# Fifteen places in the engines' lists, in the layers and in the second mixer

**Profiler page.** One profiled execution on the slowest core, in us unless ns is written; L12 is line 12 of the kernel. 1 busy time (PEld: TensorE's weight loads), 2 busy tenths in 40 slices (PEclk: granted clock), 3 DMA queues, 4 the chain that ended last, 5 costly groups with the idle time before them and its releaser, 6 DMA issues. The chain is left out here.

```text
span 2483.3 us, 33397 instructions
## 1 busy us (share of the span) xinstructions
PE 2398.9 (97%) x12826; PEld 1608.1 (65%) x12827; DVE 1224.9 (49%) x2124; ACT 833.6 (34%) x1376; POOL 39.2 (2%) x70
## 2 busy tenths in 40 slices
PE   8999999999999999999999999999999999999997
PEld 6789898888888999888887896333333333333332
DVE  6556856764764785775556677222222222211222
ACT  5345555544543555453445454000000000000001
POOL 0000000000000000000000000000000000000000
PEclk9999999999999999999999999999999999999999
DMA  9664445775665444576452249999999999999997
GB/s 354 234 220 145 150 140 180 272 259 175 233 227 184 151 147 136 198 250 230 154 164 70 87 136 352 418 410 428 429 428 400 427 411 429 428 429 428 429 429 323
DMA packets 114853, 688.50 MB, mean 277 GB/s; under 512 B 20881, under 2 KB 22321, under 8 KB 89425
## 3 DMA queue, kind: packets, MB, share of 16 engines
q1 hardware_dynamic: 106704, 655.95, 68.2%
q0 software_dynamic: 8032, 30.96, 3.6%
q10 hardware_dynamic: 2, 0.01, 0.0%
HBM read 684.75 MB, written 2.12 MB: 277 GB/s over the span
## 5 line engine op out<-in xcount | busy, mean ns | idle before, releaser
L2826 PE MATMUL ps<-following_second,con_all_whole 128*64 128x512 f32 x1584 | 353.6, 595 | 20.3 <-DMA following_second<-in_w_lin 19.8
L2826 PE MATMUL ps<-opening_second,con_all_whole 128*64 128x512 f32 x1488 | 337.1, 598 | 19.5 <-DMA opening_second<-in_w_lin 16.3
L2826 PEld LDWEIGHTS ps<-following_second,con_all_whole 128*64 128x64 f32 x1584 | 109.4, 137 | 239.6 <-issue 198.0
L2826 PEld LDWEIGHTS ps<-opening_second,con_all_whole 128*64 128x64 f32 x1488 | 104.5, 137 | 231.7 <-issue 183.2
L305 PE MATMUL ps<-hi_gu_first,h_hi_first 128*128 128x512 f32 x616 | 244.9, 398 | 0.9 <-DVE lo_gu_first L420 0.9
L305 PE MATMUL ps<-h_hi_first,w_hi_first 128*128 128x256 f32 x832 | 242.1, 291 | 1.0 <-DVE h_lo_first L260 1.0
L307 PE MATMUL ps<-hi_gu_first,h_lo_first 128*128 128x512 f32 x616 | 240.2, 390 | 0.0
L306 PE MATMUL ps<-lo_gu_first,h_hi_first 128*128 128x512 f32 x616 | 240.0, 390 | 0.0
L306 PE MATMUL ps<-h_lo_first,w_hi_first 128*128 128x256 f32 x832 | 235.7, 283 | 0.0
L307 PE MATMUL ps<-h_hi_first,w_lo_first 128*128 128x256 f32 x832 | 235.5, 283 | 0.0
L420 DVE TENSOR_TENSOR lo_gu_first<-raw_gu_first,hi_gu_first 128x1024 fp32r<-128x1024 f32 x182 | 212.7, 1222 | 29.2 <-ACT hi_gu_first L415 29.2
(11 more groups left out here) (566 smaller groups left out, 4115.9 us busy)
## 6 DMA issues: line engine op xcount, KB each, us to landing
following_second<-in_w_down SPq DMA_DIRECT2D x63, 2048.0 KB, 21.3
opening_second<-in_w_gate SPq DMA_DIRECT2D x58, 2048.0 KB, 23.5
raw_gu_first<-in_ffn_wgu SPq DMA_DIRECT2D x154, 512.0 KB, 4.9
raw_first<-in_w_mix SPq DMA_DIRECT2D x138, 512.0 KB, 3.3
opening_second<-in_w_lin SPq DMA_DIRECT2D x32, 2048.0 KB, 23.3
following_second<-in_w_lin SPq DMA_DIRECT2D x31, 2048.0 KB, 24.3
raw_d_first<-in_ffn_wd SPq DMA_DIRECT2D x60, 512.0 KB, 5.6
opening_second<-in_w_mix SPq DMA_DIRECT2D x55, 512.0 KB, 3.3
```

What stands on the lines that cost most here:

```text
L2826: mm = nc.tensor.matmul(dst[side(half), :], lhs(k), w[:, k % 4, half * HALF:(half + 1) * HALF], start=(bias is None and k == 0), stop=(k = ...
```

**Old kernel.**

- time, median of 3: 2485.98 us
- profiled execution: 2485.17 us, span 2483.3 us
- TensorE busy: 2398.9 us, 97%
- VectorE busy: 1224.9 us, 49%
- ScalarE busy: 833.6 us, 34%
- DMA: 688.5 MB, mean 277 GB/s

**Reference program.**

```python
for l in range(DEPTH):                     # DEPTH = 2
    x = x + 0.5 * _swiglu(_rmsnorm(x, ffn1_norm[l]), ...)      # FFN, width 2816
    h = _rmsnorm(x, mix_norm[l])
    z = h @ w_in[l]                        # conv, short conv, two attentions, gates
    ...
    q = _rmsnorm(a_q.reshape(...), swa_q_norm[l])              # the factors of q and k
    ...
    merged = (g[:, :, 0] * p_conf + g[:, :, 1] * p_sc
              + g[:, :, 2] * p_swa + g[:, :, 3] * p_fox)
    x = x + merged @ w_out[l]
    x = x + 0.5 * _swiglu(_rmsnorm(x, ffn2_norm[l]), ...)
# second block
h = _rmsnorm_2(x, g_mix_pre) * (1 + sc_m) + sh_m
o_na = _neighbourhood_attention(...)       # 8 heads, with a bias table
o_ml = _mlstm_branch(...)                  # rope on q and k, gates, chunks
merged = sigmoid(gate_na) * (o_na @ w_branch_na) + sigmoid(gate_ml) * (o_ml @ w_branch_ml)
x = x + gt_m * _rmsnorm_2(merged @ w_out, g_mix_post)
x = x + gt_f * _rmsnorm_2(_moe_ffn(h2, ...), g_ffn_post)       # 4 of 32 experts per token
```

**Change tried.** Items change places in the lists; nothing else is computed.

- First FFN: the squares of tile 0 behind the tile's halves; two filler matmuls in place of four.
- All other FFNs: the fourth coming lower unit is always made in the FFN's own list. Behind another FFN the residual stands ahead of the third coming lower unit; at a mixer's end all own lower units come first, then two coming ones, two residual parts, the third unit, the rest. ScalarE's coming units stand behind its own.
- Mixer: `spread` and `scale_qk` one unit later, `forget_out` too; for even attention units `act_exp` behind `act_turned`.
- Second mixer: TensorE's waits for rope are split and sit later, with the token tiles of the first value units in another order; from `ML_FIRST` on `lower(c + 2)` stands behind the first half's mLSTM work; in the merge it stands ahead of the products; factor rows and the bias table are sent later.

```diff
@@ -59,7 +59,7 @@
 ALPHA = 1.702
 LIMIT = 7.0
 WARM, WARM_CHOICE = 3, 1
-FFN_WARM, MIX_WARM, CLOSE_WARM = 4, 6, 7
+FFN_WARM, MIX_WARM, CLOSE_WARM = 2, 6, 7
 ABSENT, CHOSEN = -3.0e38, 3.0e38
 NT2 = 2 * T
 ROW_FFN, ROW_MIX, ROW_SHIFT, ROW_OUT = range(4)
@@ -631,12 +631,18 @@
             act.wait_ge(s["cond_in"], s.at("cond_in", 16))
             nc.scalar.activation(B.c_rows[0:1], B.c_rows[0:1], ACT.Silu).then_inc(s["silu"], 1)
             act.wait_ge(s["vec_in"], s.at("vec_in", 16))
-        x_there(act, 0)
-        square_sums(nc, s, B, x[:, 0, :], 0, 1)
+        def first_squares():
+            x_there(act, 0)
+            square_sums(nc, s, B, x[:, 0, :], 0, 1)
+
+        if before:
+            first_squares()
         for k in range(KD):
             tile_halves_act(act, nc, s, x_bank, gain, B.h_hi, 0, k)
             if not before and k % 2:
                 upper_unit(act, "gu", 0, k // 2)
+        if not before:
+            first_squares()
 
         def second_squares():
             act.wait_ge(s["squared"], s.at("squared", 1))
@@ -700,8 +706,7 @@
         if before:
             for k in range(4, KD):
                 tile_halves_dve(dve, nc, s, x_bank, gain, B.h_hi, B.h_lo, 0, k)
-            if behind_ffn:
-                lower_unit(dve, "gu", 0, 3)
+            lower_unit(dve, "gu", 0, 3)
             rstd_dve(dve, nc, s, B, slice(0, TC), TC)
             for k in range(KD):
                 tile_halves_dve(dve, nc, s, x_bank, gain, B.h_hi, B.h_lo, 1, k)
@@ -751,10 +756,11 @@
             dve.wait_ge(s["masked"], s.at("masked", 4))
             dve.wait_ge(s["nsink_ready"], s.at("nsink_ready", 1))
         if after:
-            for q in range(3):
-                after.lower_first(dve, q)
+            after.lower_first(dve, 0)
+            after.lower_first(dve, 1)
             add_x(dve, 0, 0)
             add_x(dve, 0, 1)
+            after.lower_first(dve, 2)
             add_x(dve, 1, 0)
             after.halves_first(dve)
             add_x(dve, 1, 1)
@@ -1128,7 +1134,7 @@
                 turn_values()
             if c == 16:
                 turn_forget()
-            if c == 18:
+            if c == 19:
                 spread()
             if c == 35:
                 conv_mean()
@@ -1239,10 +1245,12 @@
             if c == 20:
                 act.wait_ge(s["ff_in2"], s.at("ff_in2", 1))
                 nc.scalar.activation(B.ffn_, B.ffe, ACT.Ln).then_inc(s["ff_ln"], 1)
-            if j is not None and j < n_units:
+            if j is not None and j < n_units and j % 2:
                 att.act_exp(act, j)
             if j is not None and 2 <= j < n_units + 2:
                 att.act_turned(act, j - 2)
+            if j is not None and j < n_units and j % 2 == 0:
+                att.act_exp(act, j)
             if j is not None and j >= 3:
                 att.act_out(act, j - 3)
             if c == 38:
@@ -1264,9 +1272,8 @@
             merged_half(k)
         for c in range(N_MERGE + SPLIT, N_MIX):
             upper(c)
-            if c > N_MERGE + SPLIT + 1:
-                after.upper_first(act, c - N_MERGE - SPLIT - 2)
-        after.upper_first(act, 3)
+        for q in range(4):
+            after.upper_first(act, q)
 
     def on_dve(dve, after):
         ch = Chain(dve, s["chain"], s.at("chain", 0))
@@ -1431,8 +1438,9 @@
                 forget_in()
             if c == 19:
                 forget_middle()
+            if c == 20:
                 scale_qk()
-            if c == 21:
+            if c == 22:
                 forget_out()
             if TAPS_END < c <= TAPS_END + SC_K + 2:
                 short_conv(c - TAPS_END - 1)
@@ -1473,17 +1481,17 @@
                                 ALU.subtract).then_inc(s["m_lo"], 1)
         for c in range(N_MERGE + SPLIT, N_MIX):
             lower(c)
-            if c > N_MERGE + SPLIT + 1:
-                after.lower_first(dve, c - N_MERGE - SPLIT - 2)
-        after.lower_first(dve, 3)
 
         def add_x(t, half):
             dve.wait_ge(s["acc_done"], s.at("acc_done", 2 * t + half + 1))
             part = B.x[:, t, half * HALF:(half + 1) * HALF]
             nc.vector.tensor_tensor(part, part, acc[t][half], ALU.add).then_inc(s["x_done"], 1)
 
+        after.lower_first(dve, 0)
+        after.lower_first(dve, 1)
         add_x(0, 0)
         add_x(0, 1)
+        after.lower_first(dve, 2)
         add_x(1, 0)
         after.halves_first(dve)
         add_x(1, 1)
@@ -2027,10 +2035,11 @@
             pool.wait_ge(s["gains_copied"], 1)
             pool.dma_start(B.d_gain, B.gain_t).then_inc(s["gains_out"], 16)
             pool.wait_ge(s["gains_out"], 16)
-            pool.wait_ge(s["prod"], 1)
-            for row, dst in ((ROW_MIX, B.row_mix), (ROW_OUT, B.row_out)):
+            for n, (row, dst) in enumerate(((ROW_MIX, B.row_mix), (ROW_OUT, B.row_out))):
+                pool.wait_ge(s["prod"], 2 * n + 1)
                 pool.dma_start(dst, bass.AP(tensor=B.d_gain.tensor, offset=row * D, ap=[[0, P], [1, D]])).then_inc(s["rows_in"], 16)
             for n, row in enumerate((ROW_FFN, ROW_SHIFT)):
+                pool.wait_ge(s["prod"], 2 * n + 5)
                 for half in range(2):
                     pool.dma_start(B.half_rows[half * SLOTS:(half + 1) * SLOTS, n, :],
                                    bass.AP(tensor=B.d_gain.tensor, offset=row * D + half * HALF, ap=[[0, SLOTS], [1, HALF]])).then_inc(s["rows_in"], 16)
@@ -2059,7 +2068,7 @@
                     load(c)
                 if c == 2:
                     sp.wait_ge(s["cleared"], 1)
-                if c == N_MERGE2:
+                if c == N_MERGE2 + 2:
                     sp.wait_ge(s["out_copied"], n_near // 2)
                     sp.wait_ge(s["decay_out"], 3)
                     sp.wait_ge(s["prod"], 1)
@@ -2083,12 +2092,14 @@
                 if half == 0:
                     pe.wait_ge(s["lo"], c + 1)
                 if kind == "v":
-                    if half == 0 and which[1] == 0:
+                    if c == V_NEAR and half == 0:
+                        pe.wait_ge(s["rope_done"], 1)
+                    if c == V_NEAR and half == 1 or c == V_ML and half == 0:
                         pe.wait_ge(s["out"], outs_before(c))
-                        pe.wait_ge(s["rope_done"], 2 if c == V_NEAR else 4)
-                        if c == V_ML:
-                            pe.wait_ge(s["g_in"], 1)
-                    for t in (2 * half, 2 * half + 1):
+                    if c == V_ML and half == 1:
+                        pe.wait_ge(s["rope_done"], 3)
+                        pe.wait_ge(s["g_in"], 1)
+                    for t in ((2, 3, 0, 1) if c == V_NEAR else (0, 1, 2, 3))[2 * half:2 * half + 2]:
                         for j in range(2):
                             k = 2 * which[1] + j
                             w, tok = slice(j * HALF, (j + 1) * HALF), slice(t * P, (t + 1) * P)
@@ -2536,7 +2547,8 @@
                 early = NEAR_SLOTS.get((c, 0), 0) % 2 == 1 and NEAR_SLOTS[c, 0] < n_near
                 if early:
                     att.dve_max(dve, ch, NEAR_SLOTS[c, 0])
-                lower(c + 2)
+                if c < ML_FIRST:
+                    lower(c + 2)
                 if c in (1, 2):
                     halves(KD + 4 * (c - 1), 4)
                 if c == 4:
@@ -2559,6 +2571,8 @@
                             lstm.dve_max(dve, ml)
                         if 1 <= ml < n_ml + 1:
                             lstm.dve_gate(dve, ch, ml - 1)
+                    if half == 0 and c >= ML_FIRST:
+                        lower(c + 2)
                 if c == GATES_AT + 1:
                     gates_in()
                 if c == GATES_AT + 3:
@@ -2584,13 +2598,13 @@
                                                 ALU.subtract).then_inc(s["ml_lo"], 1)
 
             for c in range(KD):
+                lower(N_IN2 + c + 2)
                 dve.wait_ge(s["prod"], c + 1)
                 dve.wait_ge(s["g_sig"], c + 1)
                 both = ps[:, 4 + c % 4, :].rearrange("p (b t) -> p b t", t=T)
                 ch.link(nc.vector.tensor_tensor(B.mtmp, both, B.gates[:, c:c + KD + 1:KD, :], ALU.mult))
                 nc.vector.tensor_tensor(B.msum[:, c, :], B.mtmp[:, 0, :], B.mtmp[:, 1, :], ALU.add).then_inc(s["merged"], 1)
                 dve.wait_ge(s["merged"], c + 1)
-                lower(N_IN2 + c + 2)
                 if c >= 1:
                     dve.wait_ge(s["m_hi"], c)
                     nc.vector.tensor_tensor(B.h_lo[:, c - 1, 0:T], B.msum[:, c - 1, :], B.h_hi[:, c - 1, 0:T].bitcast(F32),

```

**Outcome.** The kernel now needs 0.69% less time.

2467.22 us, the median of 4 runs (2466.96 to 2469.15), against 2486.51 us (4 runs, 2485.02 to 2487.41): a ratio of 0.9931, 95% interval 0.9919 to 0.9943, so 14 to 20 us less, 0.7%. The forecast was 2478.0 us with a range that ended at 2471.5: right in direction, and less than half of the gain. The profiled execution of after took 2469.15 us and is the slowest of its four, and the one with the lowest mean granted clock (0.996; the others have 0.998 and 0.999): the clock fell for 3.4 us at 26 us and again, for 6.8 us, at 1999 us.

What follows compares the result with a forecast made beforehand. TensorE was taken to bound the kernel where the change acts. Waits removed summed to 9 us, plus 1 us of clock given back, less 2 us of new waits: 8 us won, 2478.0 us, between 2471.5 and 2484.0.

Steps and rivals of the forecast that it cites:

- the bound: Where the change acts, TensorE bounds the kernel, busy for 97% of the span.
- an earlier end passes through: Behind 1480 us: the expert stream starts when the second mixer ends, so an earlier end moves it whole.
- the list of waits: What TensorE waited for up to 1480 us: about 27 us, 6.4 us of it the first landing of the input.
- the mLSTM term: Second mixer, later lower half behind the mLSTM work: about 1 us of the 2.3 us on std and var goes.
- The rope term: Second mixer, rope waits: most of 1.3 us goes, entered in the sum as 1.1 us.
- the ends of stages: Own halves first at the second mixer stage's end, 1.6 us on w_lo; residual ahead of third coming half, 0.6 us.
- the spread of the factors: Spread one unit later, behind the copy of the values it waits for: nearly all of 3.2 us goes.
- two fillers: Two of four fillers go, 2.4 us, of which 1.5 us counted: VectorE is 95% busy from 25 to 50 us.
- new waits: Waits added by later halves and later exponentials: put at 2 us.
- the clock: Dips to 0.93 and 0.96 in two 25 us stretches cost some 2.7 us; 1 us counted as given back.
- The slower case: Even attention units' exponentials hold the next transpose 0.4 us in 32 units: about 13 us lost against 8 won, 2491 us.

**Why the kernel got faster by more than twice what was forecast.**

**The main cause.** TensorE sets the time up to the experts, and it stood waiting for items that VectorE had queued behind other work. The moves in the second block's mixer took most of that away: alone, on the kernel before, they took 9.5 us off (ratio 0.996, 0.9946 to 0.9974), and TensorE's starts moved by 8.8 us at just the places that changed. The order at the ends of the layers' stages took 5.9 us off alone (0.9968 to 0.9988). The moves inside the layers' mixers took 2.8 us off alone (0.9978 to 0.9997), of which the trace shows no net wait. Those three make 18.2 us; the change as a whole measured 14 to 20 us, 19.3 by medians.

**Right: the bound, and that an earlier end passes through.** The prediction read the gain from TensorE's waits, and held that the experts' stream starts with the end of the second mixer. At the first output unit TensorE was 15.8 us ahead, and at the end of the trace 16.0 us.

**Wrong: the list of waits was cut at 1480 us.** The prediction took everything behind 1480 us for the experts' stream, but the second mixer's last matmuls on TensorE run from 1502 to 1525 us. Behind the cut stood waits on w_lo of 0.7 and 1.8 us; with the matmuls around them they were worth 2.8 us, and the sum held 0. They came from a chain: the factor rows and the bias table were sent as the merge began, ScalarE waited 8.0 us for weight units there, VectorE waited for ScalarE, TensorE for VectorE. With the rows and the table alone sent early again, TensorE's starts fell back by 1.4 us of the 2.8 us (0.4 us of it a wait under a name); with VectorE's lower unit of the merge alone put back behind the products, by 0.1 us. So the later sending takes all of it by itself, and the lower unit's place takes about half; no run put both back together.

**Wrong: the mLSTM term was halved without a reason.** The sum counted 1 us of 2.3 us on std and var. A third wait of the same group, 1.4 us on another tile, was left out. With VectorE's lower units alone put back ahead of the mLSTM work all of it came back: 3.4 us in the starts of the matmuls, 2470.30 against 2467.22 us by medians of two sessions. There VectorE had idled for 4.2 us on a weight unit that nobody needed yet, with the scores behind it. The rope term was 1.1 us and came to 2.4 us: besides the 1.3 us wait under a name, the first value unit had 0.7 us that the profile gives to "issue".

**Wrong: the ends of stages, 2.2 us, came to 4.6 us.** Only one of the two mixers' ends was counted, and only half of the 1.1 us on x. With the end's order alone changed, the starts moved by 1.2, 1.3 and 2.0 us; the waits at the mixers' ends differ by about 1 us between executions, so this is no finer than that.

**Wrong the other way: 3.2 us for the spread of the factors came to about nothing.** The two waits of 1.6 us are gone from their line. With the moves inside the layers' mixers alone, TensorE's starts gained 2.8 us at the first mixer's spread and gave back 2.3 us within 25 us, 0.9 us of it as waits on w_lo; in the second layer's mixer they lost 0.2 us in sum. VectorE was busy for 28.06 of 30 us there. I read this as a wait on a full engine, which moves and does not go. The prediction had put 2 us aside for new waits, which is why its sum did not suffer as much.

**Wrong: 1.5 us for two fillers came to about nothing.** TensorE reached the second group of gate-up units at 25.2 to 25.4 us with two fillers and, in the traces whose first FFN is untouched, at 25.3 to 25.9 us with four. It waits there for VectorE's lo, up to 1.25 us with either number: VectorE sets that point. This the prediction had seen, and it counted too little of it.

**Undersized: the clock.** The prediction read a loss of 2.7 us from two dips and counted 1 us as given back. In the trace before, the granted clock is 0.66 over two stretches of 5 us, which is 3.4 us each at 1.2 instead of 2.4 GHz:

```profile
880.00:885.00 5.00, 4.62 (x25) 4.43 (x26) 4.90 (x15) 1.63 (x3) 0.00 (x0) 0.66 0.49 172
1047.00:1052.00 5.00, 4.50 (x13) 3.55 (x14) 4.00 (x5) 0.58 (x2) 0.00 (x0) 0.66 0.71 231
```

Each comes right behind a wait of TensorE, of 1.6 and 1.3 us, and each costs 1.6 us. The Trainium skill, TensorE: Matmul & The Clock Gate, section Part 1, says that the throttled clock is the default state and activity releases it; its section Terms puts the cost at the throttled time times the lost share, which for 3.4 us at half would be 1.7 us, an estimate; the trace agrees, with 1.6 us. Which wait a fall follows changes from execution to execution. Two more such falls stand in the experts' stream of that trace, at 1574 and 2018 us. Against the trace with the second mixer's moves alone, which has none there, they cost 1.7 and 1.6 us, and the end does not make it good.

Runs of one kernel differ by their mean granted clock, and their times with it: before, six runs at 0.998 took 2480.8 to 2484.1 us and six at 0.994 or 0.995 took 2487.0 to 2488.4 us. At the same 0.998 the median is 2481.7 us before and 2467.2 us after (two runs): 14.5 us, which is what the waits come to within about 1 us (2.4 + 3.5 + 2.8 + 4.6 = 13.3 us). So some 14 us of the 19.3 are waits. The rest fits the clock: its mean has a median of 0.996 over 26 later runs of before and of 0.998 over the four runs of after, and within before the runs at 0.998 are 3.0 us shorter by medians than those at 0.996. That after has fewer falls because fewer long waits are left for one to follow is argued, not shown: the experts' stream, whose code the change leaves alone, has falls too, and the four runs behind the 2486.51 us have no clock on record. Against the 2484.3 us that the 26 later runs have as their median, the 2467.22 us are 17 us less.

**Smaller points.** The list of waits up to 1480 us adds up to 26 us, where the prediction had about 27, and the two falls before 1480 us lose 3.2 us, not 2.7, since the second reaches into the next 25 us. The slower case, in which the later exponentials hold the turning of the probabilities in 32 units, did not come: TensorE's waits on pp went from 1.1 to 1.4 us.

**Open.** Of the moves inside the layers' mixers, the 0.7 to 5.5 us of the interval beside the zero net wait of the trace: at 0.998 its six runs have a median of 2480.9 us against 2481.7, so the clock can account for some 2 of the 2.8 us by which the medians differ, but no run separates the parts. Which of the three moves there (spread, scaling, exponentials) does what was not tried, nor were the fillers alone.

**What to carry to other kernels.**

Take the list of what the bounding engine waits for over the whole stretch that the change touches, and group it by place, not by name; a wait that the releasing engine had time to end earlier counts in full. Before you count one, look at the engine that releases it: where that engine is busy all the time, as at the spread here, moving an item may only shift the wait; where it idles on an item that nobody needs yet, a move of one line can be worth the whole wait, as it was in the mLSTM units here. And compare runs at the same mean clock before you put the last few microseconds down to the code.

**What the runs showed of the hardware.**

Behind waits of 1.25 to 1.9 us TensorE's clock fell to half, 1.2 GHz, for 3.4 us, in some executions and not in others. Up to 1510 us every fall in the eight traces stands behind such a wait. Of the long waits in the trace before, two in the layers had a fall behind them; with the second mixer's moves alone a fall stood behind the same spread in the other layer, at 271 us. I had read the dips of a single trace as belonging to their places. In one of the traced runs, after with the lower units ahead of the mLSTM work, the clock did not fall at all up to 1500 us:

```profile
0.00:1500.00 1500.00, 1480.20 (x8496) 1271.49 (x8498) 994.73 (x1635) 751.38 (x1215) 39.37 (x70) 1.00 0.55 190
```

In the experts' stream a fall needs no such wait. The one at 2018 us in the trace before follows 32 us in which TensorE was busy all the time at full clock, as the profile models its matmuls, with the DMA engines busy too:

```profile
1985.00:2017.00 32.00, 32.00 (x147) 11.74 (x144) 6.76 (x13) 1.98 (x4) 0.00 (x0) 1.00 1.00 422
2017.00:2022.00 5.00, 5.00 (x16) 1.37 (x17) 1.12 (x4) 0.00 (x0) 0.00 (x0) 0.66 1.00 423
```

What sets off that one stays open.
